# Two blocks on one core: couples of first tiles behind residuals, expert tiles scaled into PSUM, retention heads turned by VectorE

## The chip, the cores and the metric

One NeuronCore of a Trainium2 chip runs one program: TensorE (matrix products into PSUM), VectorE (two-operand arithmetic), ScalarE (activations, copies), GpSimd (POOL in the profile), and SyncE, whose queue starts most transfers from memory. The metric is device time of one launch in microseconds, the median of several runs. The profile is one execution recorded by the hardware.

## The reference, cut to what matters

A first block (two layers of a conditioned model: feed-forward, short convolution or attention, feed-forward, on 256 tokens of width 1024, beside 256 context tokens) feeds a second block of two layers. A layer of the second block is:

```python
x = x + head_group_mixer(rmsnorm(x), w_in, ...)           # 8 stick-breaking heads, 4 retention heads
x = x + memory_cross_attn(rmsnorm(x), rmsnorm(mem), ...)
x = x + peer_ffn(rmsnorm(x), w_pq, sub_keys, u, v)        # 8 heads choose 16 of 16384 experts each
```

The retention queries and keys are turned by a rotary table: `[x1*cos - x2*sin, x1*sin + x2*cos]` on halves of 64. The experts are computed densely here: 128 tiles of 128 experts give activations `gelu(h @ u)`, a sparse weight per token and expert is spread out from the 16 choices, and the output is the sum over 128 tiles of (activation x weight) @ v.

## The kernel before

Products are made of three matmuls in a rounded format: a value is split in a high part (rounded) and a low part (the rest), and high x high, high x low and low x high are summed in PSUM. So each weight unit of 128 x 1024 values, fetched by SyncE into one of four raw slots, is rounded by ScalarE (`refill`, L1269 to L1280, when the unit four before it has been used) and *lowered* (raw minus high) by VectorE (`low_parts`, L1767) or by GpSimd (`low_part`, L564). TensorE takes a unit when its low part is ready (`take`, L598), and SyncE fetches into a slot when the unit that lay there has been lowered (`issue`, L449: the n-th fetch waits for n-3 lowered units). Units are used in one fixed order by all engines; each engine's program is written out by hand with counting semaphores.

Which engine lowers is fixed by count. In the first block VectorE lowers everything. In each layer of the second block GpSimd lowers `UNITS_POOL` units, from the fifth of the layer: projections, memory, queries, the 128 hidden expert units, and the first four units of the output weights. VectorE takes the rest, and the first four of the next layer.

The places that the change touches, in order of a layer:

- **Last down tiles of the first block** (`add_last`, L1845): per tile of 1024 outputs VectorE adds the residual, waits for ScalarE's rounded part of the next layer's input, makes its low part, lowers two units, and sums squares (`gather`, L1751).
- **Input projections** (`to_sbuf` of TensorE, L771): 8 tiles for the stick queries and keys, rows for values, 8 tiles for the retention queries and keys, rows, 4 gate tiles. The first tile waits for the eight columns of its input one by one (`ready`). VectorE evacuates each tile with one product by the norm's scale (`scaled_tile`, L2148).
- **Heads** (L1026 to L1090 of TensorE): scores of the stick heads; then eight matmuls with a constant matrix `turn_ret` turn the retention heads; four memory key projections (`memory_keys`) while ScalarE and VectorE make the masked logarithms of the sticks (`stick_in`); sums of the sticks, retention scores, a fifth key projection, products of the sticks (`broken`).  VectorE completes the turn with products by cosine and sine, and sums. GpSimd waits for the turned heads before it lowers on.
- **Residual tiles of mixer and memory** (`add_gained`, L1889): squares are made by ScalarE in SBUF and summed by VectorE into a PSUM bank; the first sum reads two SBUF tiles.
- **Expert queries** (from L1160 of TensorE, L2334 of VectorE): 16 query tiles with blocks of key scores between; beside them VectorE scales the layer's input `h2` into SBUF, ScalarE rounds it and VectorE makes its low part, two columns at a time.
- **Output of the experts** (`output`, L1212 of TensorE; `weigh`, L2447 of VectorE): 128 units V0 to V127, called outputs here. For each, VectorE multiplies the activations, which come back from memory two units at a time (a *pair*), by the weights, once rounded and once not, and takes the difference. In the loop before, step m waits for output m, weighs m+2 and lowers V(m+4):

```python
for m in range(4):
    wait("unit_used")
    weigh(m + 2, i * 4 + (m + 2))
    low_parts(1)
```

SyncE's loop beside it (not touched by the change):

```python
for n in range(4):
    issue(io["experts"][i * 4 + (layer * 256 + (NK + 8 + n))])
    if n % 2:
        acts_load(i * 2 + (3 + n // 2), 1 - n // 2)
```

The load of a pair thus stands in the queue behind the fetch of V(4i+9) or V(4i+11), with no wait of its own: that fetch waits for the lowering of V(4i+5) or V(4i+7), which comes after the weighing of the pair that lay there before.

Of the kernel before, what the change touches and what calls it, by code (L numbers as in the profile page):

```python
# [20 lines left out]
P = 128  # L21
D = 1024
KD = D // P
# [41 lines left out]
UNITS_POOL = UNITS_ROUTED + NK  # L65
# [12 lines left out]
MIX_CONSTS = ["ones64", "tri", "causal", "turn_ret"]  # L78
# [64 lines left out]
def two_blocks(nc, io):  # L143
# [6 lines left out]
    with ctx:  # L150
# [183 lines left out]
        inverse_tile = hot[:, 3072:3072 + TOK]  # L334
        q_heads = qk[:, 0:4, :].rearrange("p c (g t) -> p (c g) t", g=2)
# [224 lines left out]
        def _(pool):  # L560
# [15 lines left out]
            T["head_ready"].n = 5  # L576
            for layer in range(LAYERS):
# [15 lines left out]
        def _(pe):  # L593
# [176 lines left out]

            def to_sbuf(n, rhs, t, fresh=False, rows=0, between=None, ready=None):  # L771
# [5 lines left out]
                if fresh:  # L777
                    project_first([ps[u][:, 0:t] for u in range(4)], [rhs] * 4)
                for u in range(4 * fresh, n):
                    if u >= 4:  # L780
                        pe.wait_ge(S["evacuated"], T["evacuated"].at(first + u - 3))
                    project(ps[u % 4][:, 0:t], rhs, ready=None if u else ready)
                    if between:
                        between(u, first)
# [207 lines left out]
            for layer in range(LAYERS):  # L992
# [51 lines left out]
                for c in range(4):  # L1044
                    pe.matmul(ps[4 + c][:, :], mix_const("turn_ret"), r_qk[:, 2 * c:2 * c + 2, :], start=True, stop=True)\
                        .then_inc(S["head_turned"], 1)
                wait("z_copied", 4)
                for c in range(4):
                    memory_keys(c, c)

                for hd in range(SBH):
                    wait("stick_in")
                    if hd >= 4:
                        wait("stick_arg")
                    else:
                        keys_kept(hd)
# [7 lines left out]
                wait("head_ready", 4)  # L1064
                for hd in range(RH):
# [3 lines left out]
                        .then_inc(S["ret_scored"], 1)  # L1069
                memory_keys(4, 6)  # L1070
# [88 lines left out]
                for u in range(4):  # L1159
                    for c in query_tiles(u):  # L1160
# [4 lines left out]
                        project(ps[c % 4][:, 0:TOK], scaled_x, ready=None if c else tile_scaled)  # L1165
# [96 lines left out]
        def _(act):  # L1262
# [25 lines left out]
            def square(x, sq, k, cols):  # L1288
                act.activation(sq[:, k, cols], x[:, k, cols], ACT.Square).then_inc(S["squared"], 1)

            def squares(x, sq, cols):
                for k in range(KD):
                    square(x, sq, k, cols)

            def residual_squares(x, sq, cols, units, table=True, gained=None):
# [4 lines left out]
                for o in range(KD):  # L1300
# [7 lines left out]
                    square(x, sq, o, cols)  # L1308
# [170 lines left out]
            for layer in range(LAYERS):  # L1479
# [7 lines left out]
                squares(mem_raw, mem_squares, whole)  # L1487
# [36 lines left out]
                for c in range(4):  # L1524
                    memory_keys(c, c)
                for hd in range(SBH):
# [4 lines left out]
                    act.activation(part, part, ACT.Exp, scale=-1.0).then_inc(S["stick_exp"], 1)  # L1531
                memory_keys(4, 6)
# [48 lines left out]
                def tile_high(k):  # L1581
                    wait("scaled")
                    act.activation(h2_hi[:, k, :], h2[:, k, :], ACT.Copy).then_inc(S["tile_high"], 1)
# [124 lines left out]
        def _(dve):  # L1708
# [42 lines left out]
            def gather(sq, k, cols, part=None):  # L1751
# [3 lines left out]
                if 1 <= k < KD - 1:  # L1755
                    settle()
                    old, new = [sq[:, 0, cols] if part is None or k == end else part for end in (1, KD - 2)]
# [87 lines left out]
            def add_last(layer, sub, cols, streams, units, x=x1, sq=squares1, gained=None, then=None):  # L1845


                for o in range(KD):
# [3 lines left out]
                    add_tile(o % 2, o, layer, sub, streams, x)  # L1852
                    if gained:
# [3 lines left out]
                    low_parts(units - (then is not None and o == KD - 1))  # L1857
# [279 lines left out]
            for layer in range(LAYERS):  # L2137
# [9 lines left out]

                def scaled_tile(out, bank):  # L2148
# [18 lines left out]
                scaled_rows([sb_v[:, s, :] for s in range(2)], 0)  # L2167
                for c in range(4):
                    scaled_tile(r_qk[:, c, :], c)
                wait("rooted")  # L2170
                dve.reciprocal(inverse_of[:, 0:2], roots_of[:, 0:2]).then_inc(S["inverted"], 1)
                for c in range(4):
                    scaled_tile(r_qk[:, 4 + c, :], c)
# [22 lines left out]
                wait("mix_loaded", 16)  # L2196
                for c in range(4):
# [489 lines left out]
```

## Time and profile before

| | us |
|---|---|
| Median of 3 runs (3616.22 to 3624.16) | 3621.69 |
| The profiled execution's own time | 3620.47 |
| Its span, first to last instruction | 3618.7 |
| TensorE busy in it | 3559.0 (98%) |
| VectorE busy | 2606.5 (72%) |
| ScalarE busy | 1585.3 (44%) |
| GpSimd busy | 1028.0 (28%) |
| Mean granted clock of TensorE | 0.996 |

Times within the profile are microseconds from the span's start. Of the second block, layer one lies at 1570 to 2590 and layer two at 2590 to 3610; the output stages at 2252 to 2589 and 3271 to 3609. PE is TensorE, PEld its weight loads, DVE VectorE, ACT ScalarE, POOL GpSimd, SP SyncE; `L606` is line 606 of the kernel; "x<-y" reads as tile x made from y. A line of a helper, as L606 to L608 (the three matmuls) or L1765 (a low part), stands for many places; the tile tells which. The busy time of TensorE has modelled ends, so small waits show better as "idle before" than in its share.

### The profile page before, as it was taken

What the parts mean: (1) busy time and instruction counts of PE and PEld (TensorE: products, weight loads), DVE (VectorE), ACT (ScalarE), POOL (GpSimd) and SP (SyncE); (2) the same over time, 40 slices, a digit from 0 to 9 for tenths busy, and PEclk for the clock granted to TensorE, in tenths of its full rate; (3) what the DMA queues carried; (4) which work ended last, traced back from release to release, by engine and by line L of the source; (5) the groups of instructions that cost most, each with busy time, mean ns of one, the idle gap of its engine ahead of it and who ended that gap; (6) DMA issues with size and microseconds to landing.
All of it is one profiled execution on the core that took longest, in us unless ns stands there. A gap on an engine that the chain in (4) does not pass through costs nothing.

```text
span 3618.7 us, 65624 instructions
## 1 busy us (share of the span) xinstructions
PE 3559.0 (98%) x22742; PEld 3266.2 (90%) x22742; DVE 2606.5 (72%) x4691; ACT 1585.3 (44%) x2204; POOL 1028.0 (28%) x436
## 2 busy tenths in 40 slices
PE   9999999999999999999999999999999999999999
PEld 7888888888888879998999999888889999998887
DVE  7868787777874566645479676888743697668887
ACT  3223323223322355456555555444465555554443
POOL 0000000000000000045688777000267687881000
PEclk9999999999999999999999999999999999999999
DMA  7555544554543324663467666777745476667776
GB/s 254 187 168 164 168 134 146 168 186 146 174 157 101 104 71 145 197 215 117 148 188 234 222 220 227 247 249 254 244 148 159 146 240 215 220 226 240 253 252 211
DMA packets 203269, 682.64 MB, mean 189 GB/s; under 512 B 22497, under 2 KB 24673, under 8 KB 193889
## 3 DMA queue, kind: packets, MB, share of 16 engines
q1 hardware_dynamic: 174162, 570.31, 48.9%
q10 hardware_dynamic: 28944, 110.11, 8.7%
q8 instruction: 107, 1.75, 0.2%
q14 instruction: 56, 0.46, 0.0%
HBM read 643.63 MB, written 36.70 MB: 188 GB/s over the span
## 4 chain that ended last, share of the span: by engine, by line
PE 83%; DVE 9%; issue 2%; POOL 2%; DMA 2%; ACT 1%; SPq 0%; DVEq 0%; POOLq 0%; ACTq 0%
PE bank L606 25%; PE bank L607 25%; PE bank L608 25%; POOL low L567 2%; PE bank L1193 2%; DVE low L1765 1%; PE bank L820 1%; DVE best_p L2320 1%; DVE top_i L2320 1%; DMA acts_in<-acts_spill 1%; PE bank L798 1%; DVE best L2316 1%; DVE sums L2385 0%; DVE sums L2388 0%; DVE choice L2391 0%
## 5 line engine op out<-in xcount | busy, mean ns | idle before, releaser
L567 POOL TENSOR_TENSOR low<-raw,high 128x1024 fp32r<-128x1024 f32 x432 | 1027.8, 2385 | 2246.4 <-DVE low L1765 1920.2
L1277 ACT ACTIVATE high<-raw 128x1024 fp32r<-128x1024 f32 x1040 | 1092.0, 1056 | 1230.0 <-PE bank L608 870.7
L606 PE MATMUL bank<-h_lo,high 128*128 128x256 f32 (+1 forms) x4080 | 1250.2, 306 | 9.3 <-DVE h_lo L1842 3.2
L607 PE MATMUL bank<-h_hi,high 128*128 128x256 f32 (+1 forms) x4080 | 1246.0, 305 | 0.0
L608 PE MATMUL bank<-h_hi,low 128*128 128x256 f32 (+1 forms) x4080 | 1246.0, 305 | 0.0
L606 PEld LDWEIGHTS bank<-h_lo,high 128*128 128x128 f32 x4080 | 779.7, 191 | 45.0 <-issue 5.3
L607 PEld LDWEIGHTS bank<-h_hi,high 128*128 128x128 f32 x4080 | 779.7, 191 | 32.7 <-issue 0.7
L608 PEld LDWEIGHTS bank<-h_hi,low 128*128 128x128 f32 x4080 | 779.8, 191 | 32.1
L1765 DVE TENSOR_TENSOR low<-raw,high 128x1024 fp32r<-128x1024 f32 x612 | 732.3, 1218 | 30.8 <-ACT high L1277 29.5
L606 PE MATMUL bank<-low,weighed_hi 128*128 128x512 f32 x1024 | 390.5, 381 | 6.2 <-DVE weighed_lo L1765 6.2
L607 PE MATMUL bank<-high,weighed_hi 128*128 128x512 f32 x1024 | 389.5, 380 | 0.0
L608 PE MATMUL bank<-high,weighed_lo 128*128 128x512 f32 x1024 | 389.2, 380 | 0.0
L1868 DVE CUSTOM_DVE_ANT_0 late_junk<-late_raw,cond_rows 128x1024 f32<-128x1024 f32 x256 | 313.1, 1223 | 6.5
L606 PE MATMUL bank<-up_lo,high 128*128 128x512 f32 (+1 forms) x768 | 273.2, 356 | 3.2 <-DVE low L1765 1.7
L607 PE MATMUL bank<-up_hi,high 128*128 128x512 f32 (+1 forms) x768 | 272.8, 355 | 0.0
L608 PE MATMUL bank<-up_hi,low 128*128 128x512 f32 (+1 forms) x768 | 272.8, 355 | 0.0
L1611 ACT ACTIVATE acts_out<-bank 128x256 f32<-128x256 f32 x256 | 98.4, 384 | 329.5 <-PE bank L608 329.4
L606 PEld LDWEIGHTS bank<-low,weighed_hi 128*128 128x128 f32 x1024 | 194.1, 190 | 36.8 <-DVE weighed_lo L1765 4.9
L608 PEld LDWEIGHTS bank<-high,weighed_lo 128*128 128x128 f32 x1024 | 194.4, 190 | 27.9
L607 PEld LDWEIGHTS bank<-high,weighed_hi 128*128 128x128 f32 x1024 | 194.4, 190 | 27.3
L2432 DVE TENSOR_TENSOR weight_of<-bank,weight_of 128x512 f32 x128 | 88.4, 691 | 152.5 <-ACT weight_of L1645 151.5
L1812 DVE SCALAR_TENSOR_TENSOR x<-bank,mod,x 128x256 f32<-128x256 f32 (+1 forms) x136 | 60.6, 480 | 166.0 <-PE bank L608 164.7
(337 smaller groups left out, 4607.8 us busy)
## 6 DMA issues: line engine op xcount, KB each, us to landing
raw<-in_experts SPq DMA_DIRECT2D x512, 512.0 KB, 3.4
raw<-in_w SPq DMA_DIRECT2D x176, 512.0 KB, 4.2
late_raw<-in_mod_late ACTq DMA_DIRECT2D x64, 1024.0 KB, 4.9
acts_spill<-acts_out ACTq DMA_DIRECT2D x128, 256.0 KB, 2.3
acts_in<-acts_spill SPq DMA_DIRECT2D x128, 256.0 KB, 3.6
raw<-in_w_in SPq DMA_DIRECT2D x56, 512.0 KB, 4.2
raw<-in_w SPq DMA_DIRECT2D x64, 384.0 KB, 3.2
raw<-in_w SPq DMA_DIRECT2D x64, 320.0 KB, 3.6
```

What stands on the lines that cost most here:

```text
L567: pool.tensor_tensor(low[:, col], raw[:, col], high[:, col].bitcast(f32), ALU.subtract)\
L606: pe.matmul(out, a[0], b[1], start=start, stop=False, **more)
L607: pe.matmul(out, a[0], b[0], start=False, stop=False, **more)
L608: return pe.matmul(out, a[1], b[0], start=False, stop=stop, **more)
L1193: mm = pe.matmul(out, hot_rows[:, 1 + g % 2, q, :], hot_gated[:, g % 2, q].rearrange("p a n -> p n a"), start=True, stop=True)
L1277: act.activation(high[:, slot * UNIT:(slot + 1) * UNIT], raw[:, slot * UNIT:(slot + 1) * UNIT], ACT.Copy)\
L1611: act.activation(by_halves(acts_out[:, j % 4, :]), unpaired(ps[j % 2][:, 0:TOK]), ACT.Gelu)\
L1765: return dve.tensor_tensor(lo, whole, hi.bitcast(f32), ALU.subtract)
L1812: ins = dve.scalar_tensor_tensor(out=out, in0=bank, scalar=mod[:, bass.ds(j * 2 + col, 1)], in1=old, op0=ALU.mult, op1=ALU.add)
L1868: dve.tensor_tensor_reduce(out=late_junk, in0=late_raw[:, (2 * slot + u) * UNIT:(2 * slot + u + 1) * UNIT], in1=cond_rows[:, stream, :], s ...
L2320: mark(dve.max_index(where(g)[:, lo], values(g)[:, lo], src(g)))
L2432: dve.tensor_tensor(out, sums[:, 1], out, ALU.add).then_inc(S["spread_copied"], 1)
```

## The change

Eight edits, several of them in more than one engine's program:

1. *Couples*: where the first tile of a projection waits for its columns (`to_sbuf` with `ready`, and the first expert query), TensorE takes two units, runs columns 0 to 6 of both tiles, then column 7 of both.
2. *Lowering ahead*: in `add_last` before the second block's first layer, the two units are lowered before the low part of the layer's input is made, except in the last tile.
3. *First square in PSUM*: the first of eight squares goes to a PSUM bank, and the sum of squares runs there.
4. *Expert tiles in PSUM*: the scaled `h2` columns go to halves of two PSUM banks, two at a time; VectorE waits for the two low parts before it writes the next two columns.
5. *Turn by VectorE*: each retention head tile is evacuated with four instructions; cosine and sine tables, times the norm's scale, are made just before the first. The turning matmuls, the constant and the later products and sums go.
6. *Order of the keys*: three memory key projections (other banks) before the sums of the sticks, the fourth and fifth after the retention scores.
7. *GpSimd's wait*: it waits for the masked logarithms (`stick_in`) in place of the turned heads.
8. *Who lowers the output weights*: GpSimd lowers three units fewer. VectorE lowers two before its loop and one after it, so that step m lowers V(m+3).

```diff
-UNITS_POOL = UNITS_ROUTED + NK
+UNITS_POOL = UNITS_ROUTED + NK - (SLOTS - 1)
...
             # GpSimd
-                pool.wait_ge(S["head_ready"], T["head_ready"].next(4))
+                pool.wait_ge(S["stick_in"], T["stick_in"].next(SBH))
                 for slot in range(SLOTS):
                     low_part(slot)
-                low_parts(UNITS_POOL - UNITS_H - SLOTS)
+                low_parts(UNITS_POOL - 1 - UNITS_H - SLOTS)
+                low_part(0)
...
             # TensorE
+            def project_couple(outs, rhs, ready):
+                w = [take() for _ in outs]
+                def tiles(n, ks):
+                    for k in ks:
+                        if n == 0:
+                            ready(k)
+                        mm = paired3(outs[n], [part[:, k * P:(k + 1) * P] for part in w[n]], rhs(k), k == 0, k == KD - 1)
+                    return mm
+                for n in range(len(outs)):
+                    tiles(n, range(KD - 1))
+                for n in range(len(outs)):
+                    tiles(n, (KD - 1,)).then_inc(unit_used, 1)
...
-                for c in range(4):
-                    pe.matmul(ps[4 + c][:, :], mix_const("turn_ret"), r_qk[:, 2 * c:2 * c + 2, :], start=True, stop=True)\
-                        .then_inc(S["head_turned"], 1)
+                for c in range(3):
+                    memory_keys(c, 4 + c)
                 wait("z_copied", 4)
-                for c in range(4):
-                    memory_keys(c, c)
...
+                memory_keys(3, 7)
+                keys_kept(2)
                 memory_keys(4, 6)
...
             # ScalarE
-                act.activation(sq[:, k, cols], x[:, k, cols], ACT.Square).then_inc(S["squared"], 1)
+                out = first if first is not None and k == 0 else sq[:, k, cols]
+                act.activation(out, x[:, k, cols], ACT.Square).then_inc(S["squared"], 1)
...
             # VectorE
                     add_tile(o % 2, o, layer, sub, streams, x)
+                    if gained and o < KD - 1:
+                        low_parts(units)
                     if gained:
                         dve.wait_ge(S["residual_added"], T["residual_added"].value(o + 3))
                         lower_gained(o, x[:, o, :], gained, vecs2[:, o:o + 1])
-                    low_parts(units - (then is not None and o == KD - 1))
+                    if not gained or o == KD - 1:
+                        low_parts(units - (then is not None and o == KD - 1))
...
+                def turned_tile(c):
+                    bank, other = ps[c % 4], swapped[:, c % 2]
+                    wait("unit_used")
+                    for here, there in ((slice(0, 64), slice(64, P)), (slice(64, P), slice(0, 64))):
+                        mark(dve.tensor_tensor(by_halves(other[here, :]), unpaired(bank[there, 0:TOK]),
+                                               by_halves(inverse_sin[there, :]), ALU.mult))
+                    settle()
+                    mark(dve.tensor_tensor(unpaired(bank[:, 0:TOK]), unpaired(bank[:, 0:TOK]), by_halves(inverse_cos), ALU.mult))
+                    settle()
+                    dve.tensor_tensor(by_halves(r_qk[:, c, :]), unpaired(bank[:, 0:TOK]), by_halves(other), ALU.add)\
+                        .then_inc(S["evacuated"], 1)
...
+                wait("mix_loaded", 16)
+                for out, table in ((inverse_cos, cos_r), (inverse_sin, sin_r)):
+                    mark(dve.tensor_tensor(out, inverse_tile, table, ALU.mult))
...
                     if c > 4:
                         tile_low(2 * c - 10)
                         tile_low(2 * c - 9)
+                        wait("tile_low", 2)
+                    for k in range(2 * c - 8, 2 * c - 6):
+                        dve.scalar_tensor_tensor(out=ps[6 + k % 2][:, k % 2 * TOK:(k % 2 + 1) * TOK], in0=x2[:, k, :],
...
                 weigh(1, 1)
                 dve.wait_ge(S["low_ready"], T["high_ready"].value())
                 hold()
+                low_parts(SLOTS - 2)
                 with repeat(dve, NK // 4 - 1, all_t, {"unit_used": 4, "dve_step": 8, "high_ready": 4,
...
                         weigh(m + 2, i * 4 + (m + 2))
                         low_parts(1)
+                low_parts(1)
```

## Rows read from the trace of the kernel before

**Rows 1.** The page's first part: busy time, share, instructions of each engine

```profile
PE 3559.0 (98%) x22742; PEld 3266.2 (90%) x22742; DVE 2606.5 (72%) x4691; ACT 1585.3 (44%) x2204; POOL 1028.0 (28%) x436
```

**Rows 2.** TensorE's waits: waiting line, releaser, us in total, times, longest

```profile
PE bank L606 <- DVE weighed_lo L1765: 6.2, 5, 2.0
...
PE bank L606 <- DVE p_q_lo L1765: 3.8, 2, 1.9
...
PE bank L606 <- issue: 3.1, 5, 1.3
...
PE bank L606 <- DVE low L1765: 2.2, 5, 1.1
```

**Rows 3.** Windows of the output stages: us, engines' busy time, clock, DMA, GB/s

```profile
2257.00:2262.00 5.00, 4.98 (x15) 4.09 (x16) 2.92 (x6) 0.75 (x1) 0.00 (x0) 0.66 0.77 252
2262.00:2580.00 318.00, 317.32 (x1467) 276.50 (x1467) 281.42 (x488) 130.42 (x124) 0.00 (x0) 1.00 0.75 252
3275.40:3279.00 3.60, 3.56 (x9) 2.81 (x10) 2.31 (x4) 0.00 (x0) 0.00 (x0) 0.53 0.74 228
3570.00:3578.00 8.00, 6.53 (x31) 5.41 (x30) 5.01 (x11) 3.17 (x3) 0.00 (x0) 1.00 0.90 362
```

**Rows 4.** VectorE's timeline in the output loop: start, us, work

```profile
3303.54 0.43 DVE L2452 TENSOR_TENSOR weighed_hi<-acts_in,weight_of 128x256 fp32r<-128x256 f32 x1 [0.32 <-PE bank L608]
...
3306.04 0.42 DVE L2452 TENSOR_TENSOR weighed_hi<-acts_in,weight_of 128x256 fp32r<-128x256 f32 x1
...
3307.18 1.22 DVE L1765 TENSOR_TENSOR low<-raw,high 128x1024 fp32r<-128x1024 f32 x1
3308.73 0.43 DVE L2452 TENSOR_TENSOR weighed_hi<-acts_in,weight_of 128x256 fp32r<-128x256 f32 x1 [0.34 <-PE bank L608]
```

**Rows 5.** SyncE's timeline of the same steps

```profile
3309.09 0.33 SPq L529 DMA_DIRECT2D acts_in<-acts_spill  x1
```

**Rows 6.** The activations' tile: its loads, from issue to landing

```profile
DMA to landing us min/median/max: 2.7/3.6/7.1
```

**Rows 7.** Timeline of all engines before the second output loop

```profile
3269.58 5.07 POOL L567 TENSOR_TENSOR low<-raw,high 128x1024 fp32r<-128x1024 f32 x2 [0.74 <-ACT high L1277]
...
3269.84 2.60 DVE L2452 TENSOR_TENSOR weighed_hi<-acts_in,weight_of 128x256 fp32r<-128x256 f32 x1
```

**Rows 8.** VectorE's timeline at the expert queries of layer two

```profile
2865.42 3.98 DVE L1765 TENSOR_TENSOR h_lo<-h,h_hi 128x256 fp32r<-128x256 f32 x2
2869.32 0.41 DVE L1765 TENSOR_TENSOR p_q_lo<-bank,p_q_hi 128x256 fp32r<-128x256 f32 x1
```

**Rows 9.** Windows behind the late query, layer one, then layer two

```profile
1848.10:1856.00 7.90, 7.88 (x41) 7.88 (x42) 7.28 (x33) 3.02 (x5) 2.66 (x2) 0.57 0.44 134
2869.80:2877.70 7.90, 7.90 (x70) 7.90 (x71) 7.86 (x39) 4.36 (x7) 4.59 (x3) 1.00 0.44 133
```

**Rows 10.** VectorE's timeline at the sums of squares

```profile
1740.63 1.88 DVE L1758 TENSOR_TENSOR bank<-h 128x256 f32<-128x256 f32 x1
...
1744.29 0.42 DVE L1758 TENSOR_TENSOR bank<-bank,h 128x256 f32<-128x256 f32 x1
```

**Rows 11.** VectorE's timeline in a last down tile

```profile
1558.71 0.47 DVE L1812 SCALAR_TENSOR_TENSOR x<-bank,mod,x 128x256 f32<-128x256 f32 x1
1559.83 0.48 DVE L1842 SCALAR_TENSOR_TENSOR h_lo<-x,vecs,h_hi 128x256 fp32r<-128x256 f32 x1 [0.65 <-ACT h_hi L1307]
...
1562.84 0.48 DVE L1812 SCALAR_TENSOR_TENSOR x<-bank,mod,x 128x256 f32<-128x256 f32 x1
```

**Rows 12.** VectorE's timeline at a retention head tile

```profile
1629.22 0.42 DVE L2151 TENSOR_TENSOR r_qk<-bank,hot 128x256 f32<-128x256 f32 x1 [2.25 <-PE bank L608]
```

**Rows 13.** TensorE's groups, 1651 to 1690: count, busy us, mean ns

```profile
L1045 PE MATMUL bank<-r_qk,tables_m 128*128 128x512 f32 x8 | 5.3, 821 | 0.0
```

**Rows 14.** VectorE's timeline at the sticks of layer one

```profile
1670.08 1.43 DVE L2215 TENSOR_TENSOR soft<-soft,tables_m 128x256 f32<-128x256 f32 x4
...
1680.89 0.56 DVE L2225 TENSOR_TENSOR stick<-bank,z 128x384 f32<-128x384 f32 x1 [0.32 <-PE bank L1060]
```

More of the change, by code:

```diff
@@ L781, in to_sbuf @@
                         pe.wait_ge(S["evacuated"], T["evacuated"].at(first + u - 3))
-                    project(ps[u % 4][:, 0:t], rhs, ready=None if u else ready)
+                    if not ready or u >= 2:
+                        project(ps[u % 4][:, 0:t], rhs)
                     if between:
@@ L1062, in _ @@
                 wait("stick_arg", 4)
-                wait("head_ready", 4)
                 for hd in range(RH):
@@ L1164, in _ @@
                             pe.wait_ge(S["split"], T["split"].at(split + c - 3))
-                        project(ps[c % 4][:, 0:TOK], scaled_x, ready=None if c else tile_scaled)
+                        if c == 0:
+                            project_couple([ps[n][:, 0:TOK] for n in range(2)], scaled_x, tile_scaled)
+                        elif c > 1:
+                            project(ps[c % 4][:, 0:TOK], scaled_x)
                     if u == 0:
@@ L1486, in _ @@
                 wait("mem_loaded", 16)
-                squares(mem_raw, mem_squares, whole)
+                squares(mem_raw, mem_squares, whole, ps[7][:, TOK:2 * TOK])
                 used(4)
@@ L1756, in gather @@
                     settle()
-                    old, new = [sq[:, 0, cols] if part is None or k == end else part for end in (1, KD - 2)]
+                    old = sq[:, 0, cols] if part is None else part
+                    new = sq[:, 0, cols] if part is None or k == KD - 2 else part
                     mark(dve.tensor_tensor(new, old, sq[:, k, cols], ALU.add))
@@ L2552, in constant_columns @@
     }
-    for name, half in (("turn_axial", 32), ("turn_ret", 64)):
-        turn = np.zeros((P, P))
-        for c in range(P):
-            if c // half % 2 == 0:
-                turn[c + half, c] = -1
-            else:
-                turn[c - half, c] = 1
-        one[name] = turn
+    half, turn = 32, np.zeros((P, P))
+    for c in range(P):
+        if c // half % 2 == 0:
+            turn[c + half, c] = -1
+        else:
+            turn[c - half, c] = 1
+    one["turn_axial"] = turn
     f = np.float32
@@ L2576, in constant_columns @@
             lay([one["turn_axial"], np.cos(axial), np.sin(axial)]),
-            lay([one[n] for n in MIX_CONSTS] + [np.cos(ret), np.sin(ret), decay.reshape(P, -1)]))
+            lay([one[n] for n in MIX_CONSTS] + [np.cos(ret), np.sin(ret) * np.where(i < 64, 1, -1)[:, None], decay.reshape(P, -1)]))
 def column_units(w):
```

52 lines of the change are left out of this document (22 added, 30 removed).

## The prediction

> **What bounds the kernel now.** I read the page first: TensorE is busy for 98% of the span and VectorE for 72% [rows 1], so little can be won, and an edit that makes TensorE wait costs its full wait. Then TensorE's waits, to see whom it waits for: those on which the change bears are for the weighed experts, for the low half of the expert queries, "issue", and for lowered weights [rows 2]; all its waits together are under 60 us. Then the output stage (the second half of each layer's experts, 128 units of twelve matmuls, twice), in windows: 318 us hold 1467 matmuls, about 2.6 us a unit, TensorE full, the DMA engines busy at 0.75 and 252 GB/s [rows 3]. There VectorE's and SyncE's timelines matter more than TensorE's, because the change moves a step in them.
>
> **Lowering in the output stage: the term that decides.** In step m of this loop VectorE waits for output m, weighs expert m+2 and lowers one unit: V(m+4) before, V(m+3) after, because GpSimd stops three units earlier and VectorE does only two of these ahead of the loop. Each lowering thus falls one step later. SyncE hangs on it: it fetches V(v) into the slot that the lowering of V(v-4) frees, and the activations of pair 2i+3 are issued behind the fetch that waits for V(4i+5), those of pair 2i+4 behind the one for V(4i+7). Pair 2i+3 is wanted in step 4i+4. Before, V(4i+5) was lowered in step 4i+1, with two whole steps in between; now in step 4i+2, with one.
>
> The rows price it. The step that begins at 3306.04 ends its lowering at 3308.40, so a step is 2.36 us of VectorE; the pair of steps 3303.54 to 3308.73 is 5.19 us, which is TensorE's pace [rows 4]. SyncE issues the weights at once and the activations at 3309.09, 0.69 us after the lowering's end [rows 5]. They land 2.7 to 7.1 us after issue, median 3.6 [rows 6]. So today the pair is there at about 3312.7, wanted at 3308.73 + 5.19 = 3313.9: 1.2 us to spare. One step later it is some 1.4 us late, and then a ring closes: landing, weighing and lowering (2.36), issue (0.69), landing again. What is queued behind the waiting weighing on VectorE is the lowering that releases the next fetch, so lateness is not caught up. A pair then takes 2.36 + 0.69 + landing + 0.1 (estimate for the semaphore) instead of 5.19.
>
> - Landing at the median 3.6: 6.75, 1.56 more per pair. At the least, 2.7: 5.85, 0.66 more.
> - I take 3.45, near the median, a little under it because the same bytes are then spread over a quarter more time: 6.60, 1.41 more. The ring has 61 links per layer (pairs 2 to 62): 122 x 1.41 = 172, less about 1.25 us per layer by which TensorE's queue of one unit covers the first lateness: **+170 us**. By the least landing +78, by the median +188.
>
> The Trainium skill (DMA: Bandwidth & Descriptors, Anatomy of one DMA, measured there on another issue path) gives about 2.0 us fixed plus bytes at 436 GB/s; for the weights and activations together, 768 KB, that is an estimate of 3.8 us from the first issue, about 3.2 from the second. No row has such a pair alone on the queues; by that price a pair would take 6.35 us and the term would be about +139.
>
> **Stage start.** Before the loop the two weighings stand 2.6 us for one 0.42 us product, beside GpSimd's lowering of two units [rows 7]; TensorE waits 2.0 us in each layer [rows 2], and right behind it the granted clock is 0.66 over 5 us and 0.53 over 3.6 us, that is at the lower level for part of it, 1.7 us lost each time [rows 3]. GpSimd's last units go to VectorE behind the weighings, where 2 x 1.2 us fit beside the first output. Gain 4.0 + 3.4 = 7.4; at least nothing, if something else waits there.
>
> **Expert tiles into PSUM.** The low parts read two SBUF tiles and take 3.98 us for two where 0.41 us is the length of one [rows 8]; the query's low half behind them is late by 1.9 us in each layer [rows 2]. From PSUM the second SBUF operand is gone, and the new wait for the two low parts (TensorE's evacuation on ScalarE comes 2.7 us apart, the pair needs under 1) is met at once. Gain 3.8, and 3.4 where the clock was 0.57 over 7.9 us in one layer and 1.00 in the same stretch of the other [rows 9]: 7.2; if the clock falls all the same, 3.8. The later choice stays as late relative to TensorE, since its chain starts from a query tile that TensorE delivers.
>
> **First square in PSUM.** The one sum with two SBUF operands takes 1.88 us, the others 0.42 [rows 10]; it is the cause of four of the five "issue" waits [rows 2], 3.1 less the 1.3 of the longest: gain 1.8.
>
> **Couples, and lowering ahead of the low part.** At the end of the last feed-forward layer VectorE waits 0.65 us for ScalarE in every tile of 4.13 us [rows 11], and TensorE for it. With the lowerings in that gap the tile is 3.5 us of VectorE. TensorE's waits there are 1.7 of the 2.2 for the lowering, the 1.3, and 0.6 at the eighth column, which the couple puts 2.4 us later: gain 3.6. At the other couples TensorE arrives as the column does, so they gain nothing; in exchange the first weights' slot comes free 2.4 us later, which the ring of four slots (three units, 8 us ahead) absorbs.
>
> **Retention heads.** Removed: the eight turning matmuls, 5.3 us in layer one, where the clock falls [rows 13], 3.1 in layer two. Added: per head tile four VectorE instructions in place of one; the halves are not in the trace, so each costs between half of and all of 0.42: at the most 1.7 us under a projection tile where VectorE idles 2.25 [rows 12]; nothing. The two tables cost 0.8 us before the first head tile, under the row projection's end. SyncE's and GpSimd's orders: GpSimd now waits for the last mask rather than for the turned heads, some 3 us earlier. TensorE then reaches the sticks with three key projections done instead of the turn and four. The masks end near 1670.5, the eight additions end at about 1675.4 instead of 1681.4 [rows 14], and one key projection (2.7) comes behind them: 3.5 us earlier in layer one, 2.3 in layer two. Gain 5.8; between nothing, if the sticks come that much later, and 8.
>
> **Sum.** The profiled execution took 3620.5 us (span 3618.7). 3620.5 + 170 - 7.4 - 7.2 - 1.8 - 3.6 - 5.8 = 3764.7. The median of the runs shown is 1.2 higher: **3765 us**.
>
> **Rivals.**
> - *The activations still arrive in time* (the other side): then only the gains remain, 3595 us, faster. For it: just 11 weighings wait for them today in a loop of 128 pairs, and some loads land in 2.7. Against: the ring holds TensorE's pace only if landing takes no more than 5.19 - 2.36 - 0.69 - 0.1 = 2.04 us, below the least of 128 [rows 6]. Chance 0.06, mostly that I misread the order of the semaphores.
> - *The clock falls too*: TensorE idles 1.4 us in each pair. After idle 2.0 us the clock fell (0.53), but with a wait of 1.5 us in the stretch 3570 to 3578 it stayed 1.00 [rows 3]. One fall costs 1.7 us, of which the idle 1.4 absorbs most: 0.3 x 122 = 37 more, 3800 us. Chance 0.10. The Trainium skill (TensorE: Matmul & The Clock Gate, HAM oscillation) tells of a kernel whose clock falls at each wait for a transfer; the rows here show it for the longer wait alone.
> - *The queues, less loaded, land near their least*: 2.7 to 3.0 us gives +78 to +115, so 3673 to 3709. Chance 0.10: the least landings are those of single loads, and the activations go out 0.6 us behind a weight load of twice their size.
> - *Forecast*: 0.74.
>
> **Range and chances.** Between landing 2.85 with all gains (3690) and landing 3.6 without most gains or with the falling clock (3820): 3690 to 3820 holds the forecast, the clock and part of the third rival. About 0.2% is what a measurement of this kernel tells from no change. Faster by more: 0.06; within: 0.01; slower: 0.93.
>
> **What would show it.** In the output stage the pair of steps at 6.3 to 6.8 us instead of 5.19, about 61 waits per layer of the weighing for the activations instead of 11 in all, TensorE waiting some 1.4 us once per two units for the low weighed tile, DMA rate down to about 200 GB/s there. At its start no blocked weighing. In the rest: no wait for the query's low half, sums of squares all at 0.42, no turning matmuls and the broken sticks' products 2 to 4 us earlier after the scores. The prediction is wrong if the activations' fetch is not released by the lowering, or if landing falls to 2 us.

## The result, and the profile after

| | before | after |
|---|---|---|
| Median | 3622.93 us | 3783.44 us |
| Ratio, after to before | | 1.0447 (95%: 1.043 to 1.0464) |
| The profiled execution's span | 3618.7 | 3779.7 |

The change makes the kernel 4.5% slower. Forecast were 3765 us and 3690 to 3820. One of the six executions after took 6204.76 us at a mean granted clock of 0.556 and is left out of the ratio; the other five took 3777.78 to 3788.97 us.

First the page of the kernel after, engine by engine (busy time, share of the span, instructions), beside [rows 1]:

```profile
PE 3575.6 (95%) x22726; PEld 3250.1 (86%) x22726; DVE 2581.4 (68%) x4725; ACT 1582.8 (42%) x2204; POOL 1010.9 (27%) x430
```

No engine has more to do than before (TensorE's busy time, whose ends are modelled, is 17 us higher with 16 instructions fewer). TensorE's share falls because it waits; its waits, beside [rows 2] (waiting line, releaser, us in total, times, longest):

```profile
PE bank L608 <- DVE weighed_lo L1789: 156.0, 119, 5.5
...
PE bank L1074 <- DVE stick L2256: 3.0, 2, 1.5
...
PE bank L608 <- issue: 1.6, 1, 1.6
...
PE bank L608 <- DVE low L1789: 0.5, 1, 0.5
```

The wait of 6.2 us for the weighed experts has become 156.0 us, in 119 waits: about one per pair. The query's low half is gone from the list, "issue" and the lowered weights have shrunk, and the sticks have a new wait.

To find where the time went, the starts of TensorE's first products of each kind were read from both traces (the choice: the products that spread out the chosen experts):

| Stretch (from the start of the first named product to the next) | layer one, before | after | layer two, before | after |
|---|---|---|---|---|
| to the stick scores (layer one: from the span's start; two: from the last rows) | 1652.51 | 1647.59 | 86.14 | 86.09 |
| to the broken sticks' products | 34.49 | 30.93 | 33.17 | 31.26 |
| to the mixer's residual tiles | 43.45 | 43.45 | 43.45 | 43.45 |
| to the memory's residual tiles | 65.16 | 64.43 | 65.17 | 64.43 |
| to the key scores | 36.50 | 35.75 | 36.51 | 35.75 |
| to the choice | 133.56 | 128.12 | 130.30 | 128.12 |
| to the first output product | 286.58 | 286.58 | 286.58 | 286.58 |
| first to last output product | 336.63 | 427.13 | 340.38 | 432.06 |

All but the last row gain 21.0 us together; the output stages lose 90.5 + 91.7 = 182.2. The difference, 161.2, is that of the spans (161.0).

The output stage of the kernel after, in windows (columns as in [rows 3]), the second and third of them behind the one late load of layer one and of layer two:

```profile
2245.00:2615.00 370.00, 301.24 (x1331) 246.70 (x1330) 250.27 (x440) 118.43 (x112) 0.00 (x0) 1.00 0.58 198
2617.70:2624.50 6.80, 5.03 (x12) 4.04 (x13) 4.55 (x8) 0.72 (x1) 0.00 (x0) 0.50 0.44 139
3727.00:3730.40 3.40, 3.40 (x9) 2.69 (x8) 2.67 (x5) 0.00 (x0) 0.00 (x0) 0.50 0.52 157
```

TensorE is busy for 301 of 370 us, VectorE for 250, the DMA engines for 0.58 of the time at 198 GB/s: nothing is full. That is the mark of a ring of waits, in which each engine waits for the next and the last for the first. One turn of it, first in VectorE's timeline, beside [rows 4] (start, us, work, idle time before it and who ended it), then in SyncE's, beside [rows 5]:

```profile
3425.27 0.42 DVE L2486 TENSOR_TENSOR weighed_hi<-acts_in,weight_of 128x256 fp32r<-128x256 f32 x1 [2.13 <-DMA acts_in<-acts_spill]
...
3427.54 0.42 DVE L2486 TENSOR_TENSOR weighed_hi<-acts_in,weight_of 128x256 fp32r<-128x256 f32 x1
...
3431.81 0.42 DVE L2486 TENSOR_TENSOR weighed_hi<-acts_in,weight_of 128x256 fp32r<-128x256 f32 x1 [1.92 <-DMA acts_in<-acts_spill]
```

```profile
3423.31 4.82 SPq L456 DMA_DIRECT2D raw<-in_experts  x2
3428.32 0.33 SPq L531 DMA_DIRECT2D acts_in<-acts_spill  x1
```

And in the chain of waits over the same turn (start, us, what), where the order of release is plain:

```profile
3426.42 1.22 DVE low L1789
...
3427.79 0.33 SPq L456
...
3428.32 3.34 DMA acts_in<-acts_spill
3431.69 0.07 DVEq L2486
...
3431.81 0.10 DVE weighed_hi L2486
```

The lowering ends, SyncE issues the weights' fetch and behind it the activations' load, 3.3 us later that lands, and the next pair's weighing starts at once. So 6.5 us lie between the two waiting weighings. For the whole run, the activations' tile (waits of its readers; landing, beside [rows 6]):

```profile
  DMA acts_in<-acts_spill: 215.3, 100
...
DMA to landing us min/median/max: 3.2/3.5/7.7
```

### The profile page after: what moved, and what is told of

Same layout as the page of the kernel before. It is cut to its first block, busy times and chain, and to the rows that moved or that the text cites. A ratio compares the mean times of both kernels' runs of the same rounds, so it can differ in the third digit from the quotient of the medians.

```text
span 3779.7 us, 65540 instructions
## 1 busy us (share of the span) xinstructions
PE 3575.6 (95%) x22726; PEld 3250.1 (86%) x22726; DVE 2581.4 (68%) x4725; ACT 1582.8 (42%) x2204; POOL 1010.9 (27%) x430
## 4 chain that ended last, share of the span: by engine, by line
PE 68%; DVE 12%; DMA 10%; issue 4%; POOL 2%; ACT 2%; SPq 1%; DVEq 0%; POOLq 0%; ACTq 0%
PE bank L608 21%; PE bank L610 20%; PE bank L609 20%; DMA acts_in<-acts_spill 9%; DVE low L1789 4%; POOL low L569 2%; PE bank L1213 2%; DVE weighed L2486 1%; SPq L456 1%; PE bank L841 1%; DVE best_p L2351 1%; DVE top_i L2351 1%; ACT high L1297 1%; PE bank L819 1%; DVE best L2347 1%
## 5 line engine op out<-in xcount | busy, mean ns | idle before, releaser
L569 POOL TENSOR_TENSOR low<-raw,high 128x1024 fp32r<-128x1024 f32 x426 | 1010.6, 2381 | 2324.2 <-ACT high L1297 2297.3
L1789 DVE TENSOR_TENSOR low<-raw,high 128x1024 fp32r<-128x1024 f32 x618 | 739.1, 1217 | 30.6 <-ACT high L1297 29.3
L608 PE MATMUL bank<-low,weighed_hi 128*128 128x512 f32 x1024 | 401.9, 393 | 157.6 <-DVE weighed_lo L1789 156.0
L2486 DVE TENSOR_TENSOR weighed_hi<-acts_in,weight_of 128x256 fp32r<-128x256 f32 x256 | 107.9, 421 | 268.8 <-DMA acts_in<-acts_spill 215.3
```

Source lines behind the costliest of these rows:

```text
L569: pool.tensor_tensor(low[:, col], raw[:, col], high[:, col].bitcast(f32), ALU.subtract)\
L608: pe.matmul(out, a[0], b[1], start=start, stop=False, **more)
L1789: return dve.tensor_tensor(lo, whole, hi.bitcast(f32), ALU.subtract)
L2486: mark(dve.tensor_tensor(out, acts_in[:, m % 4, :], weight_of[:, j, :], ALU.mult))
```

## The experiments

The total of one execution moves by a few us with the first microseconds and with single stretches at the lower clock, so edits worth 1 to 5 us are judged by the stretches of the table above, the output stage by both.

**The eighth edit alone, on the kernel before.**

```diff
-UNITS_POOL = UNITS_ROUTED + NK
+UNITS_POOL = UNITS_ROUTED + NK - (SLOTS - 1)
...
+                low_parts(SLOTS - 2)
...
+                low_parts(1)
```

> The kernel before with edit 8 alone. Theory (the ring needs nothing of the other edits): the output stages 427 and 432 us long as in the changed kernel, a pair of steps at 6.7 us, 3622 + 182 = 3804 us (3796 to 3812). Rival (the ring closes only because the other edits move transfers or VectorE's work): under 3770.

Measured: 3792.6 us, ratio 1.0469 (1.0453 to 1.0485); stages of 423.45 and 425.37 us, a pair at 6.67. The total is 3.4 us under the range expected. The ring needs none of the other edits. The two stages are 10 us shorter than in the kernel after; landings here average 3.44 us against 3.50 and 3.57, and the late one of each stage is shorter (pairs of 8.1 and 8.6 us against 9.4 and 11.0).

**All but the eighth edit.**

```diff
-UNITS_POOL = UNITS_ROUTED + NK - (SLOTS - 1)
+UNITS_POOL = UNITS_ROUTED + NK
...
-                low_parts(SLOTS - 2)
...
-                low_parts(1)
```

> The changed kernel with edit 8 alone undone: GpSimd lowers the first four output units again and step m lowers V(m+4). Theory (all of the added time is the ring of landing, weighing, lowering and fetch that edit 8 closes; the seven other edits gained 21.0 us by the stages of the two traces): 3602 us, between 3596 and 3607, with 337 us from the first to the last output product in layer one, 340 in layer two, a pair of steps at 5.2 us, and the 2.0 us wait with the lower clock at each stage's start back. Rival (the work moved to VectorE by the other edits, or GpSimd's other wait, has a part in the loss): above 3612.

Measured: 3596.25 us, ratio 0.9938 (0.9924 to 0.9951); stages of 333.71 and 339.85, a pair at 5.18: the lower edge of the range expected. The wait of 2.0 us at the stage's start is back in both layers, the lower clock behind it in layer two alone (1.00 and 0.50). The seven other edits are a gain, and no part of the loss.

**GpSimd relieved, lowering kept on time.**

```diff
-                low_parts(SLOTS - 2)
+                low_parts(SLOTS - 1)
...
-                low_parts(1)
```

> The changed kernel, GpSimd still three units short, but VectorE lowers three units ahead of its loop in place of two, and none behind it, so that step m lowers V(m+4) as before. Theory (the one step by which the lowering, and with it the activations' fetch, comes later is all of the loss; the stage start is worth 7.4 us more): a pair of steps back at 5.2 us, about 11 waits for the activations as before, no 2.0 us wait before the loop: 3622 - 21 - 7 = 3594 us (3588 to 3601). Rival A (VectorE's three units more per layer, or the units that GpSimd gave up, are the cost): still above 3700. Rival B (three lowerings in a row ahead of the loop, 3.4 us, make the third weighing late): 3598 to 3604, with a wait of 1 to 3 us at the second or third output of each layer.

Measured: 3595.03 us, ratio 0.9928 (0.9914 to 0.9941); stages of 331.29 and 337.80; waits for the activations back at 11:

```profile
  DMA acts_in<-acts_spill: 11.6, 11
```

One more unit ahead of the loop undoes the whole loss, with GpSimd's relief and VectorE's extra units in place: rival A falls, and rival B with it, as TensorE has no wait at the first outputs. What costs 182 us is one step of order. Against all but the eighth edit the stages are 4.5 us shorter, 4.0 of which are the two waits of 2.0 us at their start; the totals (3595.03 and 3596.25) don't tell the two apart.

**Lower first, then weigh.**

```diff
+                        low_parts(1)
                         weigh(m + 2, i * 4 + (m + 2))
-                        low_parts(1)
```

> The changed kernel; in each step of the output loop VectorE lowers V(m+3) first and weighs output m+2 after it. Theory (the ring runs through the order lowering-after-weighing: the lowering that releases a fetch waits behind a weighing that waits for the landing before): the release of pair 2i+3 now hangs on the landing of pair 2i+1, not 2i+2; the ring is 0.14 + 1.2 + 2.36 + 1.2 + 0.76 + 3.5 = 9.2 us for two pairs, under TensorE's 10.4, so the pair goes back to 5.2 us: 3594 to 3615 us, where the upper part is for a weighing that ends 2.4 us after its step begins, close to TensorE's 2.59. Rival (the lowering is a step late for the weights themselves, or the transfers take 6.7 us a pair by their own rate): a pair still above 6 us, 3740 to 3785.

Measured: 3629.41 us, ratio to before 1.0025 (1.0015 to 1.0034), a pair at 5.47; the expectation missed by 14 us. The activations are on time again (VectorE waits for them 3 times), so the ring is broken as the theory says. VectorE's timeline, with one of TensorE's weight loads between, shows what is in its place:

```profile
3399.77 0.43 DVE L1789 TENSOR_TENSOR weighed_lo<-weighed,weighed_hi 128x256 fp32r<-128x256 f32 x1
...
3400.32 0.19 PEld L608 LDWEIGHTS bank<-low,weighed_hi 128*128 128x128 f32 x1 [0.42 <-issue]
...
3400.43 1.23 DVE L1789 TENSOR_TENSOR low<-raw,high 128x1024 fp32r<-128x1024 f32 x1 [0.23 <-PE bank L610]
...
3402.36 0.42 DVE L1789 TENSOR_TENSOR weighed_lo<-weighed,weighed_hi 128x256 fp32r<-128x256 f32 x1
3403.31 1.23 DVE L1789 TENSOR_TENSOR low<-raw,high 128x1024 fp32r<-128x1024 f32 x1 [0.52 <-PE bank L610]
```

VectorE waits 0.23 and 0.52 us for TensorE in turn, and 2 x 2.36 + 0.75 = 5.47. The weighed tile, ready first before, is now the last thing of a step that starts when TensorE leaves an output, 2.35 us later, with 2.59 us until it is wanted. And TensorE waits for VectorE: at every second output its first product starts 0.13 us behind the end of the weighed low tile, as it does in the kernel after, where it is known to wait for that tile; with three units ahead it starts 0.95 to 1.05 us behind it. The wait is 0.19 us and the first product behind it is 0.1 us longer, which makes the 0.29 by which a pair is longer than 5.18. Such short waits are not in the profile's list.

**Activations ahead of the fetch, in the kernel after.**

```diff
+                        if n % 2:
+                            sp.wait_ge(S["low_ready"], unit.value(1 - SLOTS))
+                            acts_load(i * 2 + (3 + n // 2), 1 - n // 2)
                         issue(io["experts"][i * 4 + (layer * 256 + (NK + 8 + n))])
-                        if n % 2:
...
-                            acts_load(i * 2 + (3 + n // 2), 1 - n // 2)
```

> The changed kernel; SyncE issues a pair's activations ahead of the fetch that they stood behind, after the same wait for the lowered unit. Theory (the ring's period is weighing and lowering 2.354 + issue 0.756 + landing + 0.143): the issue falls from 0.756 to about 0.12, the landing stays at 3.1 to 3.5 us or falls towards 2.7, the least seen, as no weights go out just ahead of it: 5.3 to 6.1 us a pair in place of 6.75, still above TensorE's 5.19, so the ring stays closed: 3783 - 122 x (0.65 to 1.4) = 3612 to 3704 us. Rival (the transfers of a pair, 1.25 MB, take 6.7 us by their own rate): no change, 3775 to 3790.

Measured: 3621.36 us, ratio to before 1.0007 (0.9998 to 1.0017): 162 us back by the order of two instructions in SyncE's queue. The issue falls to 0.226 us behind the lowering, and the landing to 2.7, since no weights go out ahead:

```profile
DMA to landing us min/median/max: 2.5/2.7/6.5
```

The ring is still closed (122 waits), only shorter. Its terms now add up in three kernels (medians of layer one, us; the issue alternates between two values 0.11 apart, and their mean is given):

| | weigh, lower | issue | landing | start | sum | a pair, measured |
|---|---|---|---|---|---|---|
| after | 2.354 | 0.756 | 3.456 | 0.143 | 6.71 | 6.68 |
| eighth edit alone | 2.354 | 0.755 | 3.432 | 0.143 | 6.68 | 6.67 |
| activations first | 2.357 | 0.226 | 2.670 | 0.143 | 5.40 | 5.39 |

**Single edits undone**, each on the kernel with three units ahead, one execution each. Couples first:

```diff
...
-                    project_couple([ps[u][:, 0:t] for u in range(2)], rhs, ready)
...
+                    project(ps[u % 4][:, 0:t], rhs, ready=None if u else ready)
...
```

> The kernel with three units ahead (a pair of steps at 5.2 us), edit 1 undone: first tiles alone again. The traces give the stretch from the last down tiles to the first scores 4.9 us to the couple and the lowering ahead together, and 0.75 us for each of the four stretches with residual tiles to the couple and the first square together. Theory (the couple hides the eighth column's delay, the first square the rest of the sums): first scores at 1648 to 1650 in place of 1647.4, waits of 0.5 to 1.4 us at the second tile, and the four stretches within 0.2 us of those with couples, as the column's delay is gone with the first square. Rival (the couples alone took the waits away): all 0.75 us come back in each of the four, with the waits shown as issue, 0.46 us.

Measured: stick scores at 1646.99 (1647.44 with couples), the four residual stretches at 64.47, 35.80, 64.48, 35.80 against 64.43, 35.75, 64.43, 35.76. No wait comes back: the theory is right about the four stretches and missed the first scores, and the rival falls. The couples gain at most 0.1 us each beside the edits around them.

```diff
-                    if gained and o < KD - 1:
-                        low_parts(units)
...
-                    if not gained or o == KD - 1:
-                        low_parts(units - (then is not None and o == KD - 1))
+                    low_parts(units - (then is not None and o == KD - 1))
```

> The kernel with three units ahead, edit 2 undone: the residual's low part before the lowerings. Theory: VectorE's 0.65 us wait per tile is back, and with it TensorE's waits for lowered units of 1.1 and three times 0.2 us; first scores 2.0 to 2.7 us later than 1647.4. Rival (the couple covers these waits too): no later than 0.5 us.

Measured: TensorE's waits from the last down tiles to the next layer:

```profile
PE bank L608 <- DVE low L1789: 3.5, 5, 2.0
```

From starts of its matmuls, 4.3 us are lost there (0.96, three times 0.38, and 2.19), against none. More than expected; the couple doesn't cover it. (The stick scores come 9.3 us later; the rest lies ahead of these tiles, where the two kernels are the same. From the start of the first of these down products to the scores it is 115.2 us before, 110.2 after, 110.3 without couples and 114.9 here.) So of the 4.9 us of this place the lowering ahead has nearly all, as far as these executions show.

```diff
-                out = first if first is not None and k == 0 else sq[:, k, cols]
+                out = sq[:, k, cols]
...
-                    old = sq[:, 0, cols] if part is None else part
+                    old = sq[:, 0, cols] if part is None or k == 1 else part
```

> The kernel with three units ahead, edit 3 undone: the first square in SBUF again, the first sum at 1.88 us. Theory (the sum's 1.5 us delays the later columns, so TensorE waits at the eighth column): the four stretches with residual tiles 0.4 to 0.75 us longer each. Rival (with the couple the eighth column has 2.4 us more, which hides the slow sum): no change in the four stretches, edit 3 is worth nothing beside edit 1.

Measured: 65.10, 36.43, 65.12, 36.44: 0.67 us longer in each of the four, with two "issue" waits back in layer one. The first square in PSUM is worth 2.7 us, and the couple hides none of it.

```profile
PE bank L608 <- issue: 0.9, 2, 0.4
```

```diff
...
+                        dve.scalar_tensor_tensor(out=h2[:, k, :], in0=x2[:, k, :], scalar=layer_vecs[:, 32 + k:33 + k],
...
-                        wait("tile_low", 2)
...
-                        dve.scalar_tensor_tensor(out=ps[6 + k % 2][:, k % 2 * TOK:(k % 2 + 1) * TOK], in0=x2[:, k, :],
...
```

> The kernel with three units ahead, edit 4 undone: the scaled expert input in SBUF again. Theory: the two low parts back at 4.0 us, a wait of 1.9 us for the query's low half in each layer, and the stretch from the first key scores to the choice at 130.2 us in place of 128.12, or at up to 133.6 where the lower clock follows the wait (it did in one of two layers before, in both with the eighth edit alone). Rival (the couple of the first query moves the chain so that the wait is gone without PSUM): 128.1 to 128.6.

Measured: 135.36 and 130.31 us to the choice, against 128.13 and 128.11; layer one is 1.8 us above the range expected. The wait for the query is back, and in layer one the clock falls behind it, for longer than in [rows 9]:

```profile
PE bank L608 <- DVE p_q_lo L1788: 4.1, 2, 2.1
```

```profile
1840.20:1850.40 10.20, 10.20 (x49) 10.20 (x50) 7.10 (x33) 3.02 (x5) 4.08 (x2) 0.51 0.36 102
```

**Two more steps on the faster kernel.** With three units ahead, the activations also go ahead of the fetch, by the same edit of SyncE's loop as above:

> The kernel with three units ahead, and the activations issued ahead of the fetch behind the same wait. Theory: a pair has 0.64 us more to spare (1.3 to 1.9 us), so that fewer of the 11 late landings make VectorE wait; TensorE lost only 2.6 us to them (one landing of 8.2 us): 3595 us with three units ahead, here 3592 to 3595. Rival (the weights, now 0.3 us behind, come late): 3597 to 3605.

Measured: 3593.5 us, ratio to before 0.9931 (0.9917 to 0.9945). The spare time of a pair grows from 1.3 to 2.6 us, VectorE waits 3 times instead of 11. By total time nothing to be told. Then, in its place, the fourth memory key ahead of the sticks:

```diff
-                for c in range(3):
+                for c in range(4):
                     memory_keys(c, 4 + c)
...
-                memory_keys(3, 7)
```

> The kernel with three units ahead, and the fourth memory key projection ahead of the sticks' sums as well. Theory (TensorE waits 1.5 us per layer for the sticks' first added heads; 2.65 us of work moved ahead fill that): broken sticks' products 1.0 to 1.7 us earlier after the scores, 2 to 3.4 us in all: 3592 us. Rival (ScalarE's copy and rounding behind the fourth key, 1.4 us, delay the sticks' exponentials by as much): no gain, 3594 to 3597.

Measured: 3589.01 us, ratio 0.9921 (0.9907 to 0.9934). The wait for the sticks' sums (1.5 us per layer) is gone; the stretch to the broken sticks is 29.72 us in layer two (30.95 without) but 30.95 in layer one (30.64). In layer one TensorE waited 0.5 us longer for ScalarE's scores, and behind that wait the clock was at the lower level, which it was not with three units ahead:

```profile
1650.70:1654.10 3.40, 3.40 (x20) 3.08 (x18) 0.38 (x1) 2.82 (x7) 0.75 (x1) 0.50 0.78 246
```

Three kernels with the key behind the retention scores have this stretch of the lower clock too (all but the eighth edit, activations first, no couples); theirs is 32.04, 31.72 and 32.16 us. Like with like, the edit gains 0.8 to 1.2 us in layer one and 1.2 in layer two, under the 2 to 3.4 expected in the main. Both edits together:

> Three units ahead, the fourth memory key ahead of the sticks, and the activations issued ahead of the fetch, all in one. Each of the last two alone came to 3589 and 3593.5 us. Theory (their gains lie in different stages and add): 3586 to 3592 us, the pair at 5.18 us with over 2 us to spare at most landings, no wait for the sticks' first sums. Rival (what differs between these kernels is where single stretches of the lower clock fall, 1.1 to 3 us each): anywhere from 3588 to 3596, not to be told from the kernel with three units ahead.

Measured: 3586.37 us (3586.11 to 3588.68 in five runs), ratio 0.9916 (0.9903 to 0.993). This is the fastest kernel of the study, 0.84% under the kernel before and about 5% under the kernel after. Its interval overlaps that of the kernel with three units ahead; that the last two steps gain is likely by the stages, not shown by the total. Its page has TensorE busy for 99% of the span:

```profile
PE 3541.1 (99%) x22726; PEld 3257.7 (91%) x22726; DVE 2595.5 (72%) x4725; ACT 1583.1 (44%) x2204; POOL 1011.2 (28%) x430
```

## Why the prediction was right, point by point

- **The total** is 18 us above the forecast. The output stages lost 19.6 us more than the forecast (182.2 against 170 - 7.4), and the rest gained 21.0 where the four terms add up to 18.4. (By its own terms the sum is 3765.9, not 3765.) That the four gains come so near is in part luck: two were sized too low and one too high, as shown below.
- **The ring** (forecast 6.60 us a pair, +170): right in place, cause and nearly in size. The pair takes 6.68 to 6.70 us in the median, 6.76 and 6.81 in the mean, and over 122 links the excess over 5.19 is about 194 us; less the freed stage start and what TensorE's queue covers, that is near the 182.2 of the stages. The step that was short is the sum of three small terms: issue 0.756 for 0.69 (it alternates between 0.70 and 0.81, and only the first was read), start 0.143 for the estimated 0.1, landing 3.50 to 3.57 in the mean for 3.45. Together 0.19 us, 23 us over the links. The median landing did come out at 3.46, but the reason given (the same bytes over more time) isn't borne out: at the full pace, with all but the eighth edit, the median is 3.4 as well. And a sum over links goes by the mean, which holds late landings that a ring can't absorb.
- **By the Trainium skill** (DMA: Bandwidth & Descriptors, Anatomy of one DMA) the estimate was 6.35 us a pair. The trace has 6.7 with the weights ahead. For the activations by themselves, 256 KB, the same rule gives an estimate of 2.6 us, and with the activations first the landing is 2.7: here it fits the load that isn't issued right behind another.
- **Stage start** (7.4): the blocked weighings are gone. Against the kernel before, three units ahead shorten the stages by 7.9 us, a part of which hangs on where late loads fall; against all but the eighth edit by 4.5, where the lower clock followed the wait in one layer and not in both. In the kernel after it is hidden in the loss.
- **Expert tiles** (7.2): 5.44 + 2.18 = 7.6 in the stretches, and 2.2 and 7.2 us come back when the edit is undone. Right in mechanism: the two low parts take 0.76 us instead of 3.98 [rows 8], and the query follows at once:

```profile
1837.93 0.76 DVE L1789 TENSOR_TENSOR h_lo<-bank,h_hi 128x256 fp32r<-128x256 f32 x2 [1.01 <-ACT h_hi L1605]
1838.60 0.41 DVE L1789 TENSOR_TENSOR p_q_lo<-bank,p_q_hi 128x256 fp32r<-128x256 f32 x1
```

- **First square** (1.8): 3.0 in the stretches, 2.7 by undoing it. The term was mis-sized: the listed wait (0.45) counts from the modelled end of the matmul before, 0.28 us after its start, where at full pace the next one starts after 0.11; from start to start it is 0.6 to 0.7. All twenty sums of this kind now take what sixteen of them took before, 0.42 us each [rows 10] (count, busy us, mean ns):

```profile
L1782 DVE TENSOR_TENSOR bank<-bank,h 128x256 f32<-128x256 f32 x20 | 8.4, 422 | 0.0
```

- **Couples and lowering ahead** (3.6): 4.9, too low by 1.3, and the step failed in its split. Part of the gain was given to the couple (the eighth column); with the lowering ahead the column is there in time anyway, and without couples at most 0.1 us is lost. A last down tile now takes 3.68 us at TensorE's pace, where it took 4.13 [rows 11], and VectorE waits for TensorE instead:

```profile
1556.03 0.48 DVE L1836 SCALAR_TENSOR_TENSOR x<-bank,mod,x 128x256 f32<-128x256 f32 x1 [0.20 <-PE bank L610]
1556.43 2.35 DVE L1789 TENSOR_TENSOR low<-raw,high 128x1024 fp32r<-128x1024 f32 x2
...
1559.71 0.48 DVE L1836 SCALAR_TENSOR_TENSOR x<-bank,mod,x 128x256 f32<-128x256 f32 x1 [0.20 <-PE bank L610]
```

- **Retention heads** (5.8): 3.56 + 1.91 = 5.5 between these two executions, but some 1 us of it is where the clock fell, which is luck. In layer one the kernel before has a stretch of the lower clock that the kernel after has not. The eighth edit alone, with the heads as before and without that stretch, takes 33.30 us there in place of 34.49; kernels with the heads changed take 30.6 to 31.0 without such a stretch and 31.7 to 32.2 with one. So the gain is 2.3 to 2.8 in layer one, like with like, and 1.6 to 2.3 in layer two: 4 to 5 in all, and the term was too high: it priced layer one at the lower clock, which comes there in some executions and not in others, before as after. (The turn's matmuls of layer two were misread as 3.1 us; the trace before has 3.7.) No run undoes edits 5, 6 and 7 one by one, so their shares are not shown. A head tile costs 1.7 us of VectorE in place of the 0.42 of [rows 12], and TensorE doesn't wait for it. A product over half the partitions takes as long as one over all (0.88 for two), the upper bound that was kept. The tables' price was wrong: two products of SBUF operands took 3.1 us in layer one and 2.7 in layer two, not 0.8, beside GpSimd's lowering as in [rows 7]; TensorE's waits there are those of before. The new wait for the sticks, 1.5 us, is part of the result.

```profile
1602.43 3.08 DVE L2211 TENSOR_TENSOR hot<-hot,tables_m 128x256 f32<-128x256 f32 x2
...
1624.31 0.87 DVE L2181 TENSOR_TENSOR hot<-bank,hot 64x256 f32<-64x256 f32 x2 [0.88 <-PE bank L610]
1625.22 0.43 DVE L2184 TENSOR_TENSOR bank<-bank,hot 128x256 f32<-128x256 f32 x1
1625.68 0.42 DVE L2186 TENSOR_TENSOR r_qk<-bank,hot 128x256 f32<-128x256 f32 x1
```

- **The rivals.** That the activations arrive in time fell, by its own bound: landings are never under 3.2 us here, and even the 2.7 us of the reordered queue leave the ring closed. Landings near their least fell for the same reason. The rival of the clock fell as well: the granted clock is 1.00 over 370 us with a wait of about 1.3 us in every pair, and in the output stages it is 0.50 only behind the two late loads, one in each layer, with waits of 4.0 and 5.5 us. The Trainium skill (TensorE: Matmul & The Clock Gate, HAM oscillation) has a kernel whose clock falls at each wait for a transfer; the trace of the kernel after agrees only for these two long waits.

## What to carry to other kernels

When a step moves by one turn of a loop, follow what it releases, down to the second instruction behind the released one in the queue: here a load without any wait of its own stood behind a fetch that waits for the lowering. Add up the ring of waits and compare it with the engine's pace; 1.2 us of spare time against a shift of 2.6 us was the whole loss. Then look for the cheapest place to open the ring: one more unit ahead of the loop, or the small load ahead of the large one.

## What the runs showed of the hardware

- A 256 KB load issued 0.53 or 0.64 us (in turn) behind a 512 KB one lands 3.4 to 3.5 us after its issue, the same load ahead of it 2.7 us.
- Late landings come at the same pair, about the 57th of 64, in nearly every kernel. In layer two of the kernel after it is there that ScalarE's queue starts the loads of the next stage, 1.5 MB in all (names, queue, count, KB each, us to landing, in the 16 us around it), while the two loads of activations take 7.7 and 3.5 us:

```profile
x<-x_spill ACTq DMA_DIRECT2D x1, 1024.0 KB, 7.6
gain_rows<-in_final_rows ACTq DMA_DIRECT2D x1, 512.0 KB, 9.6
acts_in<-acts_spill SPq DMA_DIRECT2D x2, 256.0 KB, 5.6
```

  No run moved these loads, so that they are the cause is argued.
- The same wait of about 2 us for a query was followed by the lower clock in one layer and not in the other, before (0.57 and 1.00 [rows 9]) as with the expert tiles back in SBUF (0.51 in layer one). With the lowering ahead undone the clock fell for 3.4 us at 2841.3 (0.51) with no wait of TensorE listed in the 25 us before. So a fall isn't always the price of a wait just ahead of it; what decides it was not found.
